# A triangular inverse on 64x64 quadrants, rewritten as 32x32 strips with a last off-diagonal level

**Profile.** The page is one execution under the profiler, slowest core; times in us unless marked ns, Lnnn a source line. Parts: engine busy times, 40 slices in busy tenths (PEclk is TensorE's granted clock), DMA queues, the critical chain, the costliest instruction groups (busy, mean ns, idle before and its releaser), DMA issues. The chain is left out here.

```text
span 1318.6 us, 32129 instructions; the slowest of 8 cores (1298.5 to 1318.6 us)
## 1 busy us (share of the span) xinstructions
PE 1161.1 (88%) x13532; PEld 1052.7 (80%) x13532; DVE 651.4 (49%) x1342; ACT 491.4 (37%) x1121; POOL 265.5 (20%) x489
## 2 busy tenths in 40 slices
PE   6969999999999955799999999994297959999994
PEld 6958988988999943699889889883165939999993
DVE  2047456373462543445545555532175556776433
ACT  0056335166222331224334333331155335555331
POOL 1001010010001044544534546412200010000000
PEclk9999989897788877789999999997599869999997
DMA  6646657755235211100010110003900604454521
GB/s 198 198 144 200 192 155 199 217 145 144 81 109 172 90 42 35 46 3 22 24 27 16 28 32 11 3 3 83 301 4 28 197 32 157 164 175 162 174 98 37
DMA packets 68815, 136.84 MB, mean 104 GB/s; under 512 B 11552, under 2 KB 36960, under 8 KB 68672
## 3 DMA queue, kind: packets, MB, share of 16 engines
q1 hardware_dynamic: 65344, 123.83, 31.3%
q10 hardware_dynamic: 2336, 8.46, 2.0%
q0 software_dynamic: 992, 2.50, 0.5%
HBM read 120.92 MB, written 13.95 MB: 102 GB/s over the span
## 5 line engine op out<-in xcount | busy, mean ns | idle before, releaser
L398 PE MATMUL ps_feature<-hT_high,w_in_high 128*128 128x512 f32 (+2 forms) x440 | 161.0, 366 | 5.7 <-DVE hT_low L579 5.3
L399 PE MATMUL ps_feature<-hT_low,w_in_high 128*128 128x512 f32 (+2 forms) x440 | 158.0, 359 | 0.0
L400 PE MATMUL ps_feature<-hT_high,w_in_low 128*128 128x512 f32 (+2 forms) x440 | 157.3, 357 | 0.0
L2403 PE MATMUL ps_own<-own_in_high,own_w_high 128*128 128x290 f32 (+1 forms) x416 | 127.3, 306 | 19.8 <-DVE own_w_low L2523 10.6
L358 PEld LDWEIGHTS ps_feature<-cond_silu,w_ada_ring 128*128 128x128 f32 x768 | 122.7, 250 | 12.8 <-DMA w_ada_ring<-in_w_ada 10.6
L358 PE MATMUL ps_feature<-cond_silu,w_ada_ring 128*128 128x2 f32 x768 | 120.4, 290 | 10.4 <-DMA w_ada_ring<-in_w_ada 10.4
L2523 DVE TENSOR_TENSOR own_w_low<-own_w_ring,own_w_high 128x1024 fp32r<-128x1024 f32 x74 | 90.7, 1225 | 78.3 <-ACT own_w_high L2470 78.3
L1674 POOL TENSOR_TENSOR d_minus_L<-d_matrices,delta_level_T 128x384 f32<-128x384 f32 x100 | 97.8, 998 | 146.3 <-DVE d_matrices L2193 146.3
L2404 PE MATMUL ps_own<-own_in_low,own_w_high 128*128 128x290 f32 (+1 forms) x416 | 124.6, 299 | 0.0
L2405 PE MATMUL ps_own<-own_in_high,own_w_low 128*128 128x290 f32 (+1 forms) x416 | 124.0, 298 | 0.0
L2470 ACT ACTIVATE own_w_high<-own_w_ring 128x1024 fp32r<-128x1024 f32 x74 | 78.4, 1060 | 95.6 <-PE ps_own L2405 54.0
(11 more groups left out here) (379 smaller groups left out, 2451.7 us busy)
## 6 DMA issues: line engine op xcount, KB each, us to landing
w_ada_ring<-in_w_ada SPq DMA_DIRECT2D x48, 512.0 KB, 5.9
w_in_ring<-in_w_in SPq DMA_DIRECT2D x45, 512.0 KB, 6.5
own_w_ring<-in_w_gate SPq DMA_DIRECT2D x22, 512.0 KB, 3.3
own_w_ring<-in_w_up SPq DMA_DIRECT2D x22, 512.0 KB, 3.9
own_w_ring<-in_w_down SPq DMA_DIRECT2D x22, 512.0 KB, 3.5
x_tile<-in_x_prompt ACTq DMA_DIRECT2D x16, 512.0 KB, 7.0
d_convT<-scratch_convT SPq DMA_DIRECT2D x16, 384.0 KB, 3.2
scratch_convT<-conv_sum SPq DMA_DIRECT2D x18, 256.0 KB, 3.1
```

Source lines behind the costliest of these rows:

```text
L398: pe.matmul(out, high[:, cols], h_high, start=(k == 0), stop=False)
L399: pe.matmul(out, high[:, cols], h_low, start=False, stop=False)
L400: last = pe.matmul(out, low[:, cols], h_high, start=False, stop=(k == DC - 1))
L2403: pe.matmul(out, high[:, cols], rhs_high(k), start=(k == 0), stop=False)
```

**Old kernel.**

| | before |
|---|---|
| median of 3 runs | 1312.8 us (1312.35 to 1367.46) |
| profiled execution, slowest core (core 5) | 1318.6 us |
| spans of the cores | 1298.5 to 1318.6 us |
| granted TensorE clock, mean, core 5 | 0.905 |
| TensorE (PE) busy | 1161.1 us, 88% |
| VectorE (DVE) busy | 651.4 us, 49% |
| ScalarE (ACT) busy | 491.4 us, 37% |
| GpSimd (POOL) busy | 265.5 us, 20% |
| the products of the inverse, first and last start | 536.0 and 891.6 us |

**Computes.**

```python
def gated_delta(q, k, v, g, beta, s0, chunk):       # chunk 64 (16 for the sample), 6 heads of 64
...
    lower = jnp.where(strict, jnp.einsum("...id,...jd->...ij", kb, k) * decay, 0.0)
    rhs = jnp.concatenate([v * beta, kb * jnp.exp(gc)[..., None]], -1)
    sol = lax.linalg.triangular_solve(lower + jnp.eye(chunk, dtype=F32), rhs,
                                      left_side=True, lower=True, unit_diagonal=True)
    u, w = sol[..., :dv], sol[..., dv:]
...
    def step(s, inp):
        q_i, k_i, u_i, w_i, gc_i, a_i = inp
        v_new = u_i - jnp.einsum("bhck,bhkv->bhcv", w_i, s)
        o = (jnp.einsum("bhck,bhkv->bhcv", q_i * jnp.exp(gc_i)[..., None], s)
             + jnp.einsum("bhcs,bhsv->bhcv", a_i, v_new))
...
```

**Patch.** Levels up to 4 join blocks of at most 32 rows, so X is block diagonal in 32x32 blocks until then. The change keeps X, its transpose and LX as 32 columns for each head (192 in all instead of 384) and makes each product 24 matmuls of 32x32x32, on the four diagonal 32-partition strips of the array, instead of 12 of 64x64x64. At level 1 the transpose is no longer added to the first one by VectorE: a second matmul with the identity accumulates it in PSUM. At level 5 only the lower left 32x32 block of each chunk is computed, from the unmasked matrix, by 12 matmuls of 32x32x32 per product; VectorE then puts the transposed inverse together from two column halves. GpSimd makes no mask for level 5 any more; its other masks keep their size.

```diff
@@ -1468,6 +1468,8 @@
     GATE = {0: slice(0, H), 1: slice(H, 2 * H)}
     QG, KBE, BETA, KD = range(4)
     CHUNKS = 2 * (STEPS - 1)
+    HC, TOP = C // 2, LEVELS - 1
+    HW, CROSS = H * HC, slice(H * HC, 2 * H * HC)
     with ExitStack() as ctx:
         ctx.callback(nc.all_engine_barrier)
         sb = lambda name, shape: ctx.enter_context(nc.sbuf_tensor(name, shape, F32))
@@ -1489,8 +1491,11 @@
         seq_sum_r = sb_r("d_seq_sum", [P, P])
         wgt = sb("d_weights", [P, H, 2, C])
         mats = sb("d_matrices", [P, LATE, H, 2, C])
-        L = sb("d_minus_L", [P, 2, LEVELS, H, C])
-        X_1, X, X_T, Y = (sb(f"d_{n}", [P, 2, H, C]) for n in ("inverse_first", "inverse", "inverse_turning", "LX"))
+        L = sb("d_minus_L", [P, 2, TOP, H, C])
+        X_1 = sb("d_inverse_first", [P, 2, H, C])
+        X, X_T, Y = (sb(f"d_{n}", [P, 2, H, HC]) for n in ("inverse", "inverse_turning", "LX"))
+        lower_rows, upper_rows = sb("d_lower_rows", [P, 1]), sb("d_upper_rows", [P, 1])
         XT = sb("d_inverse_T", [P, H, C])
         v_beta, k_beta, k_decay = (sb(f"d_{n}", [P, LATE, W]) for n in ("v_beta", "k_beta", "k_decay"))
         wT = sb("d_wT", [P, J, P])
@@ -1547,6 +1552,9 @@
         parts = lambda t: t.rearrange("p (j a c) -> p j a c", a=2, c=C)
         rows = lambda t: t.rearrange("p h c -> p (h c)")
+        strips = [(slice(g * HC, (g + 1) * HC), slice(g % 2 * HC, (g % 2 + 1) * HC)) for g in range(P // HC)]
+        firsts, seconds = ([strips[2 * c + a][0] for c in range(2)] for a in range(2))
@@ -1558,7 +1566,7 @@
         X_order = [(k + a, l) for k in ROUNDS for a, l in ((1, 0),) + turns if has(k + a, l) and l < last_level(k + a)]
         Y_count, X_count = ({e: i + 1 for i, e in enumerate(order)} for order in (Y_order, X_order))
         XT_count = Y_count
-        L_order = [(n, l) for n in range(STEPS) for l in range(1, last_level(n) + 1)]
+        L_order = [(n, l) for n in range(STEPS) for l in range(1, min(last_level(n) + 1, TOP))]
         L_count = {e: i + 1 for i, e in enumerate(L_order)}
         def columns(n):
@@ -1687,7 +1695,7 @@
             def later_masks(n, levels):
                 for l in levels:
-                    if has(n, l):
+                    if has(n, l) and l < TOP:
                         mask_L(n, l).then_inc(s["L_ready"], 1)
             def squared(n):
@@ -1729,11 +1737,17 @@
         @block.tensor
         def _(pe):
-            def quadrants(bank, lhs, rhs):
+            def diagonal(bank, lhs, rhs):
+                for i in range(H):
+                    for r, own in strips:
+                        last = pe.matmul(bank[r, i * HC:(i + 1) * HC], lhs(r, own, i), rhs(r, own, i), start=True, stop=True)
+                return last
+            def crossing(bank, to, lhs, rhs):
                 for i in range(H):
                     for c in range(2):
-                        r = rows_of[c]
-                        last = pe.matmul(bank[r, i * C:(i + 1) * C], lhs(r, i), rhs(r, i), start=True, stop=True)
+                        last = pe.matmul(bank[to[c], CROSS.start + i * HC:CROSS.start + (i + 1) * HC], lhs(c, i), rhs(c, i),
+                                         start=True, stop=True)
                 return last
             def norms(n):
@@ -1804,13 +1818,20 @@
             def first_inverse(n):
                 pe.wait_ge(s["X_1_ready"], n + 1)
                 bank_free("X_ready0", X_count, (n, 0))
-                quadrants(ps_X[:, 0], lambda r, i: X_1[r, n % 2, i, :], lambda r, i: K["ident"][r, r]).then_inc(s["Z_done0"], 1)
+                diagonal(ps_X[:, 0], lambda r, own, i: X_1[r, n % 2, i, own], lambda r, own, i: K["ident"][r, r]
+                         ).then_inc(s["Z_done0"], 1)
             def lower_times_inverse(n, l):
-                pe.wait_ge(s["L_ready"], L_count[n, l])
+                if l < TOP:
+                    pe.wait_ge(s["L_ready"], L_count[n, l])
                 pe.wait_ge(s["X_ready0"], X_count[n, l - 1])
                 bank_free("Y_ready", Y_count, (n, l))
-                quadrants(ps_Y, lambda r, i: L[r, n % 2, l, i, :], lambda r, i: X[r, n % 2, i, :]).then_inc(s["Y_done"], 1)
+                if l < TOP:
+                    last = diagonal(ps_Y, lambda r, own, i: L[r, n % 2, l, i, own], lambda r, own, i: X[r, n % 2, i, :])
+                else:
+                    last = crossing(ps_Y, seconds, lambda c, i: mats[firsts[c], late(n), i, 1, HC:],
+                                    lambda c, i: X[firsts[c], n % 2, i, :])
+                last.then_inc(s["Y_done"], 1)
             def add_to_inverse(n, l):
                 b = n % 2
@@ -1820,9 +1841,21 @@
                     pe.wait_ge(s["X_ready1"], XT_count[n, l - 1])
                 if l < last_level(n):
                     bank_free("X_ready0", X_count, (n, l))
-                    quadrants(ps_X[:, 0], lambda r, i: turned[r, b, i, :], lambda r, i: Y[r, b, i, :]).then_inc(s["Z_done0"], 1)
+                    diagonal(ps_X[:, 0], lambda r, own, i: turned[r, b, i, own if l == 1 else slice(0, HC)], lambda r, own, i: Y[r, b, i, :]
+                             ).then_inc(s["Z_done0"], 1)
                 bank_free("X_ready1", XT_count, (n, l))
-                quadrants(ps_X[:, 1], lambda r, i: Y[r, b, i, :], lambda r, i: turned[r, b, i, :]).then_inc(s["Z_done1"], 1)
+                if l == 1:
+                    for i in range(H):
+                        for r, own in strips:
+                            out, before = ps_X[r, 1, i * HC:(i + 1) * HC], X_1[r, b, i, own]
+                            pe.matmul(out, K["ident"][r, r], before, start=True, stop=False)
+                            last = pe.matmul(out, Y[r, b, i, :], before, start=False, stop=True)
+                elif l < TOP:
+                    last = diagonal(ps_X[:, 1], lambda r, own, i: Y[r, b, i, :], lambda r, own, i: turned[r, b, i, :])
+                else:
+                    last = crossing(ps_X[:, 1], firsts, lambda c, i: Y[seconds[c], b, i, :],
+                                    lambda c, i: turned[seconds[c], b, i, :])
+                last.then_inc(s["Z_done1"], 1)
             def solved(n):
                 pe.wait_ge(s["X_ready1"], XT_count[n, last_level(n)])
@@ -2035,7 +2068,8 @@
             def product_copied(n, l):
                 act.wait_ge(s["Y_done"], Y_count[n, l])
-                act.activation(rows(Y[:, n % 2]), ps_Y[:, 0:W], ACT.Identity).then_inc(s["Y_ready"], 1)
+                at_bank = slice(0, HW) if l < TOP else CROSS
+                act.activation(rows(Y[:, n % 2]), ps_Y[:, at_bank], ACT.Identity).then_inc(s["Y_ready"], 1)
             def wT_copied(n):
                 act.wait_ge(s["wT_done"], n + 1)
@@ -2121,6 +2155,13 @@
         @block.vector
         def _(dve):
+            dve.memset(ps_X[:, 1, CROSS], 0.0)
+            dve.memset(ps_Y[:, CROSS], 0.0)
+            for t, rows_in in ((upper_rows, firsts), (lower_rows, seconds)):
+                dve.memset(t[:], 0.0)
+                dve.drain()
+                for r in rows_in:
+                    dve.memset(t[r], 1.0)
             dve.memset(sums[:], 0.0)
             dve.tensor_copy(seq_sum_r[:], seq_sum[:, 0])
             dve.tensor_copy(ident_half[:], K["ident"][:])
@@ -2195,17 +2236,31 @@
             def inverse_begun(n):
                 dve.wait_ge(s["Z_done0"], X_count[n, 0])
-                dve.tensor_copy(rows(X[:, n % 2]), ps_X[:, 0, 0:W]).then_inc(s["X_ready0"], 1)
+                dve.tensor_copy(rows(X[:, n % 2]), ps_X[:, 0, 0:HW]).then_inc(s["X_ready0"], 1)
             def inverse_updated(n, l):
-                x, x_T, first = rows(X[:, n % 2]), rows(X_T[:, n % 2]), rows(X_1[:, n % 2])
+                x, x_T = rows(X[:, n % 2]), rows(X_T[:, n % 2])
                 if l < last_level(n):
                     dve.wait_ge(s["Z_done0"], X_count[n, l])
-                    dve.tensor_tensor(x, x, ps_X[:, 0, 0:W], ALU.add).then_inc(s["X_ready0"], 1)
+                    dve.tensor_tensor(x, x, ps_X[:, 0, 0:HW], ALU.add).then_inc(s["X_ready0"], 1)
                 dve.wait_ge(s["Z_done1"], XT_count[n, l])
-                dve.tensor_tensor(x_T if l < last_level(n) else rows(XT[:]), first if l == 1 else x_T, ps_X[:, 1, 0:W], ALU.add
-                                  ).then_inc(s["X_ready1"], 1)
+                if l == 1:
+                    last = dve.tensor_copy(x_T, ps_X[:, 1, 0:HW])
+                elif l < TOP:
+                    last = dve.tensor_tensor(x_T, x_T, ps_X[:, 1, 0:HW], ALU.add)
+                if l == last_level(n):
+                    if l < TOP:
+                        dve.drain()
+                    dve.tensor_scalar(XT[:, :, 0:HC], X_T[:, n % 2], upper_rows[:, 0:1], None, ALU.mult)
+                    if l < TOP:
+                        last = dve.tensor_scalar(XT[:, :, HC:], X_T[:, n % 2], lower_rows[:, 0:1], None, ALU.mult)
+                    else:
```

(4 more changed lines are left out.)

**Effect.** Run time went up by 7.6%.

The kernel became slower: 1412.68 us, median of 4 runs (1411.85 to 1414.65), against 1312.72 us. The ratio is 1.0761, with a 95% interval of 1.0748 to 1.0774. The prediction of 1282 us, range 1243 to 1338, had the sign wrong. Executions in which one die of the chip ran at a lower clock are left out where kernels are compared; in two of the experiments every execution was of that kind, those of the kernel before too, so they are compared on cores 0 to 3.

The account below looks back on a forecast made before the run. TensorE was taken to bound the delta stage; products saving 2.2 us a round, less longer waits, gave net 1.8 us, over 17 rounds 31 us, so 1282 us from 1312.72, range 1243 to 1338 us.

Parts of the forecast that it names:

- What bounds the stage: Delta stage: TensorE is the bound, busy 38.7 us of 40, 23.8 of them in products of the inverse.
- The record count: Inverse products: 720 records a round instead of 360, at 11 to 12 ns each, 8.3 us instead of 10.5.
- The two rows behind the 11 to 12 ns: Record spacing: wT products on four quadrants 17 ns each; eight 32-column records in the stick stage 11 ns each.
- The way to the slower side: Inverse products: 17 ns a record, 1.7 us more a round, about 1342 us; slower by over 2% had chance 0.25.
- Longer waits for GpSimd's first inverse: Delta stage: TensorE's wait of 0.48 us for GpSimd's first inverse grows by several tenths of a microsecond.

Follow-up runs that it names:

- the stream doubled: Changed kernel with each strip matmul streaming its 32 columns twice; median 1396.7 us on cores 0 to 3, against 1307.7 us for the kernel before.

**Why the prediction was wrong.**

**What bounds the stage: right for the kernel before, not for the one after.** The prediction said that TensorE's matmuls bound the delta stage, and before they did: 347.9 us busy in 365 at a clock of 0.97. After the change the supply of TensorE's code bounds it. This is the main cause of the slowdown, and one run shows it by itself: the old kernel with each 64x64x64 matmul of the inverse split in two by weight columns, with the same arithmetic and the same 0.70 us for a product where its code is there, took 1397.76 us, 5.9% more than the old kernel beside it; the changed kernel was 7.6% slower.

**How the supply works out.** Code came in blocks of 16 KB, by the packet counts 128 records with their weight loads. The three kernels with many records have very different streams and needed about the same time per block, 4.0 to 4.1 us:

| kernel | records in the stage's windows | blocks | inverse, first to last start | us per block | median from one code packet to the next | clock |
|---|---|---|---|---|---|---|
| before | 8095 | 63 | 355.6 us | 5.6 | 5.5 us | 0.97 |
| after | 14078 | 110 | 451.9 us | 4.1 | 3.8 us | 0.71 |
| old kernel, code doubled | 14007 | 109 | 443.9 us | 4.1 | 3.9 us | 0.93 |
| after, 64 columns streamed for 32 | 14057 | 110 | 444.4 us | 4.0 | 3.9 us | 0.92 |

In none of the stages did two packets of code start less than 3.2 us apart, on any core. Where TensorE stopped for over 1 us twice with one block between, it went on after 3.4 to 4.5 us (changed kernel, eight times). So some 110 blocks at the median of 3.83 us are 421 us, an estimate of what the code alone asks for, in a stage that took 356, whatever the products cost. The old products, 24 records in 0.70 us, used 128 records in 3.7 us, about as fast as code came after the change (3.83 us a block). But with the other matmuls of the round between them a block lasted 5.6 us, and the waits for "issue" in that stage came to 1.5 us.

**The record count: right, but used for the wrong limit.** The prediction had 720 records a round instead of 360, took 11 to 12 ns for each, and so 8.3 us a round for the products instead of 10.5. A single product came out at that pace: 48 records took 0.47 us in the changed kernel (751.57 to 752.04, at a clock of 1.00), 10 ns a record. The step that failed is the one from there to the round. The two rows behind the 11 to 12 ns show short stretches as well: 24 records in 0.41 us (712.23 to 712.64), and eight records from 962.68 to 962.75, which started while this pair of 512 columns, in the kernel before, was still under way:

```profile
962.15 0.60 PE L1156 MATMUL ps_z<-ckT,const_cqT 64*128 64x512 f32 x2
```

Over the stage after the change the average is 32 ns a record of any kind (451.9 us by 14078).

**The way to the slower side: wrong mechanism.** The prediction had it that a record might need 17 ns in a steady stream, and 1342 us for that. What came was no slower start of the records at the high clock (10 ns each) but stops of up to 2.4 us in the middle of a product, 52 us of them in the stage, against 1.5 us before.

**The clock: not in the prediction.** It forecast nothing of the granted clock, which fell from 0.97 to 0.71 in the stage. Two causes were told apart. With the same instructions, but 64 columns streamed where the changed kernel has 32, the clock was 0.92, so most of the fall went with the short streams. Stops did less: some 40 us of added waits in the old kernel left the clock at 0.97 on one core and at 0.93 or 0.94 on three. The low clock seems to have cost little by itself: the inverse took 450 to 459 us on the eight cores of the changed kernel, at 0.67 to 0.72, and 439 to 444 us on four cores with the 64 columns, at 0.90 to 0.92, with code packets as far apart (3.83 to 3.96 us in the median on those eight, 3.88 to 3.91 us on the four). That code catches up while the clock is low is argued from this and was not tested alone. The clock may also be why the part of the change that adds no code brought nothing: the last level alone, on the old kernel, made two products a round shorter, 0.49 us instead of 0.70, but the clock of the stage was 0.93 to 0.96 instead of 0.97 to 0.99, and no gain could be measured.

**Longer waits for GpSimd's first inverse: did not come.** The prediction let them grow by several tenths of a microsecond a round. They summed to 7.3 us in the stage before, on core 5, and to 4.8 us in the changed kernel, presumably as the stops for code left GpSimd time. With 64 columns streamed for 32 they were 8.0 to 9.4 us on four cores, hardly more than the 8.5 us of the same cores before.

What stays open: how many of the 96 us the waits would leave if code were free. No run had the strips, a high clock and enough code at once. Nor does a run show why a block takes 3.8 us, when its packet was about 1 us on the way (1.00 us in the median, core 5 of the changed kernel).

**What to carry to other kernels.**

After this change the number of TensorE's instructions set the time, not that of its columns. In the changed kernel a block of 256 instructions came every 3.83 us in the median, and in no run's stage did two start less than 3.2 us apart: by 128 records that is 30 ns a matmul record with its weight load. The old inverse products used 29 ns a record (0.70 us by 24) and so ran near that pace; the tiling that halved the columns of each matmul and doubled the number of matmuls lost 7.6%. It can be read from the packets of the instruction queue (108 before, 155 after) and from the idle time released by "issue" (1.5 us before, 52 us after, in the inverse). In another kernel, set the matmuls per microsecond of the stage beside the pace of its own code packets before doubling them.

The granted clock is worth a look before a gain is counted from smaller matmuls alone: here the short last level, with no more instructions in its products, came with 0.93 to 0.96 in the stage instead of 0.97 to 0.99, and no gain could be measured.

**What the runs showed of the hardware that was not expected.**

- On four 32x32 strips 48 f32 records of 32 columns took 0.47 us (changed kernel, clock 1.00), and of 64 columns 0.70 us (the stream doubled, clock 1.00). The 24 records of 64x64 quadrants with 64 columns also took 0.70 us (before, clock 1.00).
- TensorE was busy in 851.29 of 853 us and was granted 0.52 of its clock: with one whole-array matmul added behind each of the first five heads of a strip product, the two kinds took turns.
- In that run the added bf16 matmul of 128x128 weights and 128 columns started 0.26 us after the eight strip records before it, and they 0.22 us after the last such matmul: 0.48 us a head at a clock of 0.50.
- 33 waits of 1.2 us on average, for a DMA, made the kernel 50 us longer, with the stage's clock at 0.97 on one core and 0.93 to 0.94 on the three beside it.
- One 16 KB packet of code was about 1 us on the way (in the median 0.96 us before and 1.00 us after, core 5), and yet no two started less than 3.2 us apart in the stage, in the kernel before as in the changed ones.
